# Weights of the last stage cast to bf16 in DRAM during FFN 1, key stores on SyncE, later row loads, and gates by tanh

**Trace summary.** How to read it: one execution, slowest core, us unless ns; L and a number is a source line. 1 busy time by engine, 2 the same in 40 slices (tenths; PEclk the granted TensorE clock), 3 DMA queues, 4 the chain that set the end, 5 groups by cost and what they waited for, 6 DMA issues and landing times.

```text
span 2767.9 us, 44606 instructions; the slowest of 8 cores (2736.0 to 2767.9 us)
## 1 busy us (share of the span) xinstructions
PE 2334.1 (84%) x13976; PEld 1162.5 (42%) x13976; DVE 1209.6 (44%) x2452; ACT 918.8 (33%) x2194; POOL 391.5 (14%) x815
## 2 busy tenths in 40 slices
PE   3999797899999999988888867776788789788996
PEld 1445343444444444444544433343343344344553
DVE  2334143454555554544543333424442643744442
ACT  1122121344453353444444377342031122123220
POOL 1010110111111111123343112111000000000100
PEclk9999899899999999999999987888899899898998
DMA  6999997555455535357698863659568634543432
GB/s 144 175 162 215 220 246 175 183 171 168 164 170 172 190 126 181 126 141 185 143 171 178 197 194 117 172 149 223 169 152 185 219 129 150 201 175 113 162 122 92
DMA packets 108818, 465.60 MB, mean 168 GB/s; under 512 B 21456, under 2 KB 34384, under 8 KB 73136
## 3 DMA queue, kind: packets, MB, share of 16 engines
q1 hardware_dynamic: 68192, 317.60, 34.3%
q0 software_dynamic: 40400, 145.15, 28.1%
HBM read 470.30 MB, written 102.31 MB: 207 GB/s over the span
## 4 chain that ended last, share of the span: by engine, by line
PE 55%; DMA 19%; ACT 8%; issue 7%; DVE 6%; SPq 2%; POOL 2%; DVEq 0%; ACTq 0%; POOLq 0%
PE ps L1314 20%; PE ps L1334 14%; DMA arena<-w_gu 5%; PE ps L1350 4%; DMA wscr<-arena 4%; ACT arena L1612 3%; PE ps L2476 2%; PE ps L2433 2%; DMA arena<-w_d 2%; DMA o_kv<-arena 2%; DMA arena<-wscr 1%; DVE arena L1773 1%; PE ps L1300 1%; SPq L2755 1%; DMA arena<-cdk 1%
## 5 line engine op out<-in xcount | busy, mean ns | idle before, releaser
L1314 PE MATMUL ps<-arena 128*128 128x512 bf16 x4224 | 973.9, 387 | 87.0 <-DMA arena<-w_gu 50.6
L1314 PEld LDWEIGHTS ps<-arena 128*128 128x128 bf16 x4224 | 412.0, 100 | 571.4 <-issue 134.0
L1334 PE MATMUL ps<-arena 128*128 128x512 bf16 x2200 | 494.6, 384 | 16.2 <-DMA arena<-w_d 16.1
L1672 DVE SCALAR_TENSOR_TENSOR arena<-arena,ps 128x512 f32<-128x512 f32 x264 | 181.3, 687 | 477.6 <-ACT arena L1525 477.6
L1525 ACT ACTIVATE arena<-ps 128x512 f32<-128x512 f32 x264 | 158.2, 599 | 529.7 <-PE ps L1314 519.2
L1334 PEld LDWEIGHTS ps<-arena 128*128 128x128 bf16 x2200 | 214.6, 99 | 272.6 <-issue 31.9
L1656 DVE SCALAR_TENSOR_TENSOR arena<-arena 128x1024 bf16<-128x1024 f32 (+1 forms) x136 | 173.7, 1281 | 233.3 <-POOL arena L1857 232.8
L1612 ACT ACTIVATE arena<-ps,arena 128x256 bf16<-128x256 f32 x384 | 176.7, 473 | 207.8 <-DVE arena L1773 207.6
L1678 DVE TENSOR_TENSOR arena<-ps,arena 128x512 bf16<-128x512 f32 x264 | 182.1, 690 | 67.0 <-PE ps L1314 57.5
L1512 ACT ACTIVATE arena<-arena 128x1024 bf16<-128x1024 f32 x136 | 143.1, 1053 | 177.1 <-DVE arena L2670 61.3
L1855 POOL TENSOR_SCALAR arena<-arena 128x1 f32<-128x1 f32 x136 | 27.0, 199 | 1061.3 <-ACT arena L1512 1053.1
(11 more groups left out here) (216 smaller groups left out, 2324.8 us busy)
## 6 DMA issues: line engine op xcount, KB each, us to landing
arena<-wscr SPq DMA_DIRECT2D x171, 1024.0 KB, 5.7
wscr<-arena SPq DMA_DIRECT2D x42, 1024.0 KB, 11.8
arena<-w_gu POOLq DMA_DIRECT2D x33, 1024.0 KB, 14.0
arena<-hs SPq DMA_DIRECT2D x30, 512.0 KB, 16.2
arena<-wscr SPq DMA_DIRECT2D x18, 768.0 KB, 5.1
arena<-w_d POOLq DMA_DIRECT2D x12, 1024.0 KB, 12.7
arena<-xo SPq DMA_DIRECT2D x17, 512.0 KB, 13.7
hs<-arena POOLq DMA_DIRECT2D x17, 512.0 KB, 11.2
```

The source lines that it names most:

```text
L1314: ins = e.matmul(self.ps[f.i][:, 0:512], lhsT=wv[:, w, k, col], rhs=self.uT1[:, k, 0:512], start=(k == 0), stop=(k == 7))
L1334: ins = e.matmul(self.ps[f.i][:, :], lhsT=self.hT[:, s.f0 + k, x * 128:(x + 1) * 128], rhs=wv[:, k, :], start=(s.part == 0 and k == 0), st ...
L1672: e.scalar_tensor_tensor(out=t[:, 0:512], in0=t[:, 0:512], scalar=1.0, in1=self.ps[g.i][:, :], op0=ALU.add, op1=ALU.mult).then_inc(self.fr ...
```

**Starting point.**

| | before |
|---|---|
| time, median of 3 runs (range) | 2768.69 us (2766.44 to 2771.46) |
| profiled execution, time | 2769.4 us |
| profiled execution, span of its slowest core (7) | 2767.9 us |
| TensorE, matmuls | 2334.1 us, 84% |
| VectorE | 1209.6 us, 44% |
| ScalarE | 918.8 us, 33% |
| DMA queue q1 (hardware) | 317.60 MB, 34.3% of 16 engines |
| DMA queue q0 (software, GpSimd's) | 145.15 MB, 28.1% |
| 1 MB reload arena<-wscr, x171, median to landing | 5.7 us |
| 1 MB store wscr<-arena, x42 | 11.8 us |
| 1 MB cast load arena<-w_gu, x33 | 14.0 us |

**Reference program.**

```python
def decoder_layer(x, pos, attn_a, attn_b, mem_k, mem_v, ffn1, mix, cross, ffn2):
    h = swiglu_half(x, *ffn1)                      # x + 0.5 * (silu(u @ w_gate) * (u @ w_up)) @ w_down, u = rmsnorm(x)
    q_a, k_a, v_a, q_b, k_b, v_b, g_a, g_b = project_mixers(h, pos, mix_norm, w_in)
    o_a, lse_a = attn_a(q_a, k_a, v_a)             # sliding window of 128, sinks
    ...
    o_b = jnp.sum(wts[..., None] * jnp.stack(outs), axis=0)      # dilated windows, dilations 1, 4 and 16
    branch_a = o_a.astype(h.dtype).reshape(n, s, Q_A_W) @ w_branch_a
    branch_b = o_b.astype(h.dtype).reshape(n, s, KV_B_W) @ w_branch_b
    h = h + (jax.nn.sigmoid(g_a) * branch_a + jax.nn.sigmoid(g_b) * branch_b) @ w_out
    h = h + cross_attn(h, mem_k, mem_v, *cross)    # softmax over 256 memory rows, 4 heads, w_mem_q and w_mem_o
    h = swiglu_half(h, *ffn2)
    return h, k_a, v_a, k_b, v_b
```

**Patch.**

- Thirty weight tiles, all that the last stage and the gates use, are cast by DMA from DRAM to DRAM (wlate), in sixty halves of 64 partitions, by GpSimd's queue: one half at every second item of FFN 1 and at four of the six down items, from the third block on. Every use of these weights, the first too, is then a plain load on SyncE. Their casts into SBUF and their stores in scratch are gone. Before the first of these loads SyncE waits for all sixty casts.
- The stores of keys and values (o_kv) and of the memory's (o_mem) are issued by SyncE, no longer by GpSimd.
- The attention's outputs for rows of blocks 2 and 3 of the last stage (ml) are loaded in the down items of two blocks before; the stored gates (gl) at item 3 of FFN 2 and the rows (load3) at item 6, no longer at -4 and 4.
- The gates' Sigmoid becomes Tanh of half the argument; VectorE multiplies the branch by (tanh + 1), and the output projection's sum takes a factor 0.5.

```diff
@@ -20,6 +20,7 @@
 EPS = 1e-6
 NEG = -1e30
 NW = 3
+LATES = ("gate", "br", "out", "mq", "mo", "gu2", "d2")
 WCAP = 4096
 XS = 9
 KCS = (8, 8, 6)
@@ -77,10 +78,13 @@
         j.i, j.name, j.g, j.n = len(self.jobs), name, g, n
         j.slot = j.i % NW
         j.uses = 0
+        j.late = name in LATES
         j.passing = name in ("gu1", "d1") and (name, g) not in self.passed
-        j.first = j.passing or (name, g) not in self.scr
+        j.first = not j.late and (j.passing or (name, g) not in self.scr)
         if j.passing:
             self.passed.add((name, g))
+            j.origin = j
+        elif j.late:
             j.origin = j
         else:
             if j.first:
@@ -103,6 +107,7 @@
                 j.store = 16 * self.stores[j.slot]
 
 
+LATE = (("gate", 4), ("br", 4), ("out", 2), ("mq", 1), ("mo", 2), ("gu2", 11), ("d2", 6))
 WSHAPES = {"gu1": (11, 4096), "d1": (6, 4096), "gu2": (11, 4096), "d2": (6, 4096), "in": (4, 4096), "hkv": (1, 4096), "ha": (1, 2048),
            "gate": (4, 4096), "br": (4, 1536), "out": (2, 4096), "mq": (1, 4096), "mk": (1, 4096), "mv": (1, 4096), "mo": (2, 2048)}
 
@@ -146,6 +151,7 @@
         self.mv_d = dt("mv_d", [128, 1024], BF16, "Internal")
         self.cmkb = dt("cmkb", [16, 256, 512], BF16, "Internal")
         self.cmvb = dt("cmvb", [16, 256, 512], BF16, "Internal")
+        self.wlate = {n: dt("wlate_" + n, [g, 128, WSHAPES[n][1]], BF16, "Internal") for n, g in LATE}
         self.sgd = {c: dt("sgd%d" % c, [128, 8 * w], BF16, "Internal") for c, w in ((1, 1024), (2, 1024), (3, 1280))}
 
         self.arena = es.enter_context(nc.sbuf_tensor("arena", [128, 110400], BF16))
@@ -346,6 +352,7 @@
         self.s_bl = [sem("cache_b_loaded%d" % i) for i in range(2)]
         self.s_qs = sem("sample_queries")
         self.s_cc = sem("memory_cast")
+        self.s_wc = sem("late_weights_cast")
         self.s_mskc = sem("memory_mask")
         self.s_clk = [sem("memory_k_loaded%d" % i) for i in range(4)]
         self.s_clv = [sem("memory_v_loaded%d" % i) for i in range(2)]
@@ -600,6 +607,8 @@
         self.blocks3, self.mls, self.mks, self.cks, self.xunits = [], [], [], [], []
         self.sgs = None
         self.nsg = 0
+        self.casts = [(n, g) for n, k in LATE for g in range(k)]
+        self.ncast = 0
         self.step("const")
         self.plan1()
         self.plan3()
@@ -695,6 +704,8 @@
                 for (at, fn, n) in small:
                     if at == f:
                         fn(n)
+                if b.i >= 2 and f % 2 == 0:
+                    self.plan_wc(b.gu[-1].u)
                 if 2 <= b.i < 5 and f % 4 == 1 and self.ncc < 16:
                     s = self.step("cc")
                     s.i, s.after = self.ncc, b.gu[-1].u
@@ -728,6 +739,8 @@
                         if x == k - 1:
                             self.plan_nb(n)
                     self.plan_dn(b, half, part, "d1")
+                    if b.i >= 2 and part:
+                        self.plan_wc(b.gu[-1].u)
                     for x, n in enumerate(ns):
                         if x == k:
                             self.plan_na(n)
@@ -739,6 +752,13 @@
                         self.sample_slot(b)
 
 
+
+    def plan_wc(self, at):
+
+        if self.ncast < 2 * len(self.casts):
+            s = self.step("wc")
+            s.n, s.after = self.ncast, at
+            self.ncast += 1
 
     def samples_open(self):
 
@@ -1116,13 +1136,13 @@
 
         nt = len(b.idx)
         first = b.c == 0
-        if f == 4 and not first:
+        if f == 6 and not first:
             self.plan_load3(b)
-        if f == -4 and not first:
+        if f == 3 and not first:
             self.plan_gl(b, (0, 1, 2))
         for x in range(nt):
             p = x if b.c == 3 else x + 1
-            if f == -4:
+            if f == -4 and b.c < 2:
                 self.plan_ml(b, x)
                 b.ml[x] = self.mls[-1]
             if f == p:
@@ -1256,6 +1276,10 @@
                 for part in range(3):
                     k = half * 3 + part
                     self.plan_dn(b, half, part, "d2")
+                    if c < 2 and 1 <= k <= len(self.blocks3[c + 2].idx):
+                        o = self.blocks3[c + 2]
+                        self.plan_ml(o, k - 1)
+                        o.ml[k - 1] = self.mls[-1]
                     if nxt:
                         if k < len(nxt.idx):
                             self.plan_nf(nxt, k)
@@ -1816,9 +1840,9 @@
 
 
     def pool(self, e):
-        do = {"na": self.pool_na, "st": self.pool_st, "qj": self.pool_qj, "vs": self.pool_vs, "V": self.pool_V, "mk": self.pool_mk, "ys": self.pool_ys,
+        do = {"na": self.pool_na, "st": self.pool_st, "vs": self.pool_vs, "V": self.pool_V, "mk": self.pool_mk, "ys": self.pool_ys,
               "msk": self.pool_msk, "alk": self.pool_alk, "alv": self.pool_alv, "blk": self.pool_blk, "blv": self.pool_blv, "qs": self.pool_qs,
-              "cc": self.pool_cc, "sc": self.pool_sc, "gs": self.pool_gs}
+              "cc": self.pool_cc, "wc": self.pool_wc, "sc": self.pool_sc, "gs": self.pool_gs}
         e.dma_start(out=self.identb, in_=self.ident_d[:, :]).then_inc(self.s_c[0], 16)
         e.dma_start(out=self.masks, in_=self.masks_d[:, :, :]).then_inc(self.s_c[1], 16)
         e.memset(self.mhalf, -0.5).then_inc(self.s_const, 1)
@@ -1863,7 +1887,7 @@
         r = t.row
         e.dma_start(out=self.hs[r:r + 128, :], in_=self.x[t.slot]).then_inc(self.s_xst[t.slot], 16)
 
-    def pool_qj(self, e, s):
+    def sp_qj(self, e, s):
         t, f = s.t, s.fill
         if s.j not in (0, 1):
             return
@@ -1910,7 +1934,7 @@
 
     def sp(self, e):
         do = {"const": self.sp_const, "ld": self.sp_ld, "v4": self.sp_v4, "v16": self.sp_v16, "gain": self.sp_gain, "ml": self.sp_ml, "sst": self.sp_sst,
-              "clk": self.sp_clk, "gl": self.sp_gl, "mkl": self.sp_mkl, "clv": self.sp_clv}
+              "clk": self.sp_clk, "gl": self.sp_gl, "mkl": self.sp_mkl, "clv": self.sp_clv, "qj": self.sp_qj, "mk": self.sp_mk}
         self.sp_at = 0
         self.kept = set()
         for s in self.steps:
@@ -1941,8 +1965,13 @@
                     e.dma_start(out=self.wscr[j.i][:, :], in_=self.wslot[j.slot][:, 0:j.n]).then_inc(self.s_ws[j.slot], 16)
             else:
                 self.w_free(e, j)
-                e.wait_ge(self.s_ws[j.origin.slot], j.origin.store)
-                e.dma_start(out=self.wslot[j.slot][:, 0:j.n], in_=self.wscr[j.origin.i][:, :]).then_inc(self.s_wr[j.slot], 16)
+                if j.late:
+                    e.wait_ge(self.s_wc, 32 * len(self.casts))
+                    src = self.wlate[j.name][j.g, :, 0:j.n]
+                else:
+                    e.wait_ge(self.s_ws[j.origin.slot], j.origin.store)
+                    src = self.wscr[j.origin.i][:, :]
+                e.dma_start(out=self.wslot[j.slot][:, 0:j.n], in_=src).then_inc(self.s_wr[j.slot], 16)
 
     def sp_keep(self, e, j):
         if j.first and j.store and j.name not in ("gu1", "d1") and j.i not in self.kept:
@@ -2338,6 +2367,13 @@
             ins = e.tensor_scalar(out=q[:, c, k * 32:k * 32 + 24].rearrange("p (g t) -> p g t", g=3), in0=self.QS[:, 4 + c:10:2, u.s * 8:u.s * 8 + 8],
                                   scalar1=self.sinkt[:, 10 + h:11 + h], scalar2=None, op0=ALU.mult)
         ins.then_inc(self.s_qs, 1)
+
+    def pool_wc(self, e, s):
+        name, g = self.casts[s.n // 2]
+        n = WSHAPES[name][1]
+        r = slice(64 * (s.n % 2), 64 * (s.n % 2) + 64)
+        self.filled(e, s.after)
+        e.dma_start(out=self.wlate[name][g, r, :], in_=self.w[name][g, r, :]).then_inc(self.s_wc, 16)
 
     def pool_cc(self, e, s):
         i = s.i
...
@@ -2556,12 +2592,12 @@
         r = s.j
         for f, out in ((s.a, sa[r]), (s.g, sb[r])):
             e.wait_ge(self.full[f.i], f.k)
-            e.activation(out=out[:, 0:512], in_=self.ps[f.i][:, :], func=AF.Sigmoid).then_inc(self.free[f.i], 1)
+            e.activation(out=out[:, 0:512], in_=self.ps[f.i][:, :], func=AF.Tanh, scale=0.5).then_inc(self.free[f.i], 1)
         if s.tail:
             f = s.tail
             e.wait_ge(self.full[f.i], f.k)
-            e.activation(out=sa[r][:, 512:640], in_=self.ps[f.i][:, 0:128], func=AF.Sigmoid)
-            e.activation(out=sb[r][:, 512:640], in_=self.ps[f.i][:, 128:256], func=AF.Sigmoid).then_inc(self.free[f.i], 1)
+            e.activation(out=sa[r][:, 512:640], in_=self.ps[f.i][:, 0:128], func=AF.Tanh, scale=0.5)
+            e.activation(out=sb[r][:, 512:640], in_=self.ps[f.i][:, 128:256], func=AF.Tanh, scale=0.5).then_inc(self.free[f.i], 1)
 
     def act_mq(self, e, s):
         if s.b.c == 0 and s.j == 0:
@@ -2648,14 +2684,14 @@
             e.wait_ge(self.s_mm, s.mm - 1)
         n = 512
         e.wait_ge(self.full[s.a.i], s.a.k)
-        e.tensor_tensor(out=self.m[:, s.j, 0:n], in0=self.ps[s.a.i][:, :], in1=ga[:, 0:n], op=ALU.mult).then_inc(self.free[s.a.i], 1)
```

(22 more changed lines are left out.)

**Effect.** The kernel needs nearly the same time, 0.44% less.

The changed kernel takes 2759.72 us (median of 20 runs) beside 2770.07 us for the kernel before on the same chips (20 runs). The ratio is 0.9956, with a 95% interval of 0.9935 to 0.9977: faster by 0.44%, where 2.8% was forecast (2692 us against 2768.69). The profiled execution took 2752.57 us, with a span of 2750.8 us on its slowest core (core 4; before it was core 7 with 2767.9).

What follows compares the result with a forecast made beforehand. The last stage should be bound by TensorE but waits for weights; 57 (waits) + 13 (SyncE's queue, clock) + 14 (Tanh) - 8 (casts in FFN 1) = 76 us gained, giving 2692 us, range 2655 to 2738.

Steps and rivals of the forecast that it cites:

- What bounds the last stage: Last stage: should be TensorE-bound but waits 32.6, 11.5 and 7.0 us for cast weights and 30.4 us for reloads.
- The size of that gain: Last stage: 57 us from shorter weight waits, perhaps 13 more from SyncE's queue and the clock.
- 57 us for waits: Last stage: three groups of cast-load waits and a 17.7 us reload wait make 68.8 us; 57 counted as gained.
- 13 us for the clock and SyncE's order: Last stage: loads queued behind SyncE's waits for gates and rows, and the clock sinking to 0.80, give perhaps 13 us.
- Tanh gates: Between gates and attention's Exp: 36 table loads, 46.2 us of ScalarE, go; 14 us on the path near 1600 to 1700 us.
- What the casts cost in FFN 1: FFN 1: 26.5 MB of casts, 142 us of DMA, share from about 0.55 to 0.75; 8 us lost.
- The forecast's own way to the other side: FFN 1: casts crowd queues, reloads and key stores land late, 15 us lost in each of six blocks; 2780 us; slower 0.08.
- Key stores: Stores of keys and values, moved from GpSimd to SyncE: change their queue and hardly their time.

**Why the prediction was wrong.**

The main cause of the measured outcome (0.44% faster, where 2.8% was forecast): the sixty casts of weights from DRAM to DRAM, put into FFN 1, cost nearly as much there as the last stage gained. Added alone to the kernel before, with nothing using them, they took it from 2764.99 to 2840.85 us (+2.64%, interval 2.09% to 3.19%) and delayed the start of the gates by 83.6 us; in the changed kernel that start came 81.8 us late and the rest took 98.9 us less, which leaves 17.1 us of the span and 0.44% of the time.

- **What bounds the last stage (right).** The forecast said that the last stage waits for first loads that are cast on the way, and for stores in scratch that keep a slot busy. With both gone, TensorE's waits there for gate/up weights are 19.6 us where cast loads made 32.6 and reloads 30.4, waits for down weights 11.5 us before and none after, and the clock from 1900 to 2000 us is 0.93 where it was 0.80.
- **The size of that gain (nearly right).** It counted 57 us for waits and 13 us for the clock and SyncE's order, 70 in all. TensorE's waits for weights from 1600 us on fell from 92.3 us to 24.4. The stretch from the first gates to the end is 98.9 us shorter; with Tanh gates alone it is 35.5 us shorter; what is left for weights and row loads is 63.4 us. That is a difference between the spans of three profiled cores, and the later row loads weren't tried by themselves.
- **Tanh gates (right in kind, too small).** It counted 36 activation-table loads gone and 14 us on the path. 44 went, and with the gates changed alone the kernel took 25.8 us less (two runs), 18.8 us of the span between the first gates and the first branch product and 16.7 after it.
- **What the casts cost in FFN 1 (the step that failed).** It counted 8 us, because TensorE hardly waits for DMA there, weights are loaded two items ahead and the DMA share would rise only from about 0.55 to 0.75. The term measured 76 us by the times, with the casts added alone. The share was sized too low: at the average price of GpSimd's queue, 5.4 us per MB, and with 26.5 MB it came to 142 us of DMA; the trace with the casts alone shows 202 us for 27.8 MB, 7.3 us per MB, and a share of 0.76 to 0.82 from 600 to 900 us. But the larger error was to spread the cost evenly over 750 us and to take two items of lead as enough. The third to fifth blocks of FFN 1 already carry sixteen casts of the memory cache. With those moved three blocks later and every weight cast left in place, the first down item of the third block started at 528.3 us (572.3 with both kinds, 529.3 before), and the three blocks together lost 6.4 us and not 80.7. The whole kernel kept most of the loss even so, 2809.42 us against 2757.07, 1.99% and not 2.64%: of 51.0 us lost up to the gates 32.8 are in the sixth block, where the two kinds of casts then met, 218.0 us long where it was 185.2.
- **How it reached TensorE.** In the third block by the weights. A weight job (one tile of 1 MB) is worth 7.35 us of TensorE there (the chain of waits of the kernel before has its matmuls at 650.97, 658.32 and 665.67 us), so two jobs of lead are about 15 us, an estimate from these rows. The 1 MB reloads landed in 6.5 us at the median and 14.2 at most before, in 15.6 and 19.5 with the weights' casts without the memory's, and in 22.9 and 32.6 in the changed kernel: TensorE waited 1.2, 7.3 and 38.3 us for them. So most of the delay was hidden until it passed the lead, and that fits a loss that comes with both kinds of casts and with neither alone. In the fourth and fifth it went mostly by the attention: stores of its outputs landed in 5.3 us and not 2.7 at the median, VectorE waited 19.3 us for the buffers behind them, ScalarE's copies came late, and TensorE waited 42.4 us for those from 500 to 1600 us, where it was 23.8. There TensorE also ran at a lower granted clock, 0.95 and 0.96 where it was 0.99, and was busy 10.4 us longer in the two for the same matmuls. This second chain is read from the traces and wasn't cut by a run of its own.
- **Traffic rather than the queue.** Sixty plain f32 copies of the same bytes on SyncE's hardware queue, in place of the casts, gave 2844.34 us, as much as the casts, and the attention's output stores, on another queue, still landed in 4.4 us. So the cost needs neither the cast nor GpSimd's queue. How much of the copies' cost came from standing before the reloads in SyncE's own queue wasn't tried. Whether the DMA engines or the memory behind them are what they share stays open.
- **The forecast's own way to the other side** was the crowding of FFN 1 with 15 us lost in each of six blocks, 90 us, and it set 2780 us with little of the clock regained. The casts stand in four blocks only; the loss was 81.8 us, 77.4 of it in three, and the gain held as well. The end, 2759.72 us, fell between the two cases, and outside of the range of 2655 to 2738 us. With the casts begun one block later the same kernel took 2725.95 us against 2764.99, which lies in the range, though it still lost 54.7 us before the gates and so not for the reason forecast.
- **Key stores (right).** They were said to change their queue and hardly their time. Put back on GpSimd in the changed kernel they gave 0.9949 of the kernel before, where the changed kernel has 0.9956.

**What to carry to other kernels.**

Work that is moved off a busy stage into a quiet one is paid at the place where it lands: before moving DMA traffic, list what else the target stretch has in flight that doesn't show as a wait yet, and not only its mean busy share. Transfers that TensorE doesn't wait for still delay those that it does need; the lead of the weight loads in us (about 15 here) and the time for which a store holds its buffer say how much delay is free. Such a cost isn't a sum: two streams that each stay within the lead can pass it together. A gain and a loss of 80 to 100 us look like no effect in the total: align two traces at milestones (the first item of each block) before asking why nothing happened.

**What the runs showed of the hardware.**

- DMA from DRAM to DRAM took 7.3 us of the DMA engines' time per MB of output with a cast (202 us for 27.8 MB) against 5.4 us per MB over all that GpSimd's queue did before; plain copies of the same total bytes took 191 us for 41.7 MB of output (40.1% of 2844.8 us less 34.3% of 2767.9 us) and cost the kernel the same time.
- A 1 MB reload that landed in 5.7 us at the median of the kernel before took up to 32.65 us where two kinds of casts ran beside it.
- The DMA share doesn't say what is moved: with both kinds of casts the core moved 148 GB/s from 400 to 450 us at a share of 0.80, without the memory's casts 189 GB/s at 0.93. The two stretches carry different transfers, and the traces name no cause.
- A change between Sigmoid and Exp or Tanh came with a table load of 1.283 us on ScalarE each time. Without 44 of them, 56.5 us of ScalarE, the kernel took 25.8 us less.
